# State-space stage: gated projection's weights requested between units, scans of four pole sets in one instruction

**Profile.** One profiled execution on the slowest core, in us unless ns is written; L12 is line 12 of the kernel. 1 busy time (PEld: TensorE's weight loads), 2 busy tenths in 40 slices (PEclk: granted clock), 3 DMA queues, 4 the chain that ended last, 5 costly groups with the idle time before them and its releaser, 6 DMA issues. The chain is left out here.

```text
span 2747.2 us, 30445 instructions
## 1 busy us (share of the span) xinstructions
PE 2647.1 (96%) x11884; PEld 2030.1 (74%) x11884; DVE 1423.5 (52%) x2302; ACT 573.0 (21%) x1074; POOL 934.3 (34%) x766
## 2 busy tenths in 40 slices
PE   8999999999999999999999899999997689999999
PEld 7888888888568888886644556888643544888888
DVE  6444412588746544423498634555562842655521
ACT  2000000332201010002245532222203411222200
POOL 5545331431424444340000223443020833344441
PEclk9999999999999999999999999999998899999999
DMA  7455422221124545421121011223322222222221
GB/s 236 163 169 164 135 84 77 77 76 49 60 64 138 178 161 176 138 85 51 59 64 62 16 47 62 92 92 93 112 50 84 75 81 77 74 81 92 87 86 58
DMA packets 248410, 262.90 MB, mean 96 GB/s; under 512 B 31864, under 2 KB 232908, under 8 KB 248140
## 3 DMA queue, kind: packets, MB, share of 16 engines
q1 hardware_dynamic: 232620, 206.77, 24.0%
q10 hardware_dynamic: 15648, 54.18, 5.8%
HBM read 253.97 MB, written 6.29 MB: 95 GB/s over the span
## 5 line engine op out<-in xcount | busy, mean ns | idle before, releaser
L637 PE MATMUL ps<-hT,ring 128*128 128x256 f32 x2816 | 653.7, 380 | 3.3 <-DVE hT L982 1.2
L637 PEld LDWEIGHTS ps<-hT,ring 128*128 128x128 f32 x2816 | 534.5, 190 | 80.3 <-issue 3.6
L637 PE MATMUL ps<-phase,ring 128*128 128x256 f32 x2112 | 498.6, 379 | 0.5 <-DVE act_t L713 0.4
L565 POOL TENSOR_TENSOR ring<-ring 128x512 f32<-128x512 f32 (+1 forms) x124 | 158.8, 1281 | 924.9 <-DMA ring<-in_ffn_w 442.7
L637 PEld LDWEIGHTS ps<-phase,ring 128*128 128x128 f32 x2112 | 400.4, 190 | 55.2 <-DVE act_t L713 0.8
L693 PE MATMUL ps<-phase,ring 128*128 128x256 f32 x1848 | 400.6, 379 | 1.0 <-issue 1.0
L693 PEld LDWEIGHTS ps<-phase,ring 128*128 128x128 f32 x1848 | 350.6, 190 | 48.8 <-issue 1.4
L719 DVE TENSOR_TENSOR act_t<-u,ps 128x256 f32<-128x256 f32 x176 | 73.4, 421 | 234.3 <-PE ps L637 234.1
L568 POOL TENSOR_TENSOR ring<-ring 128x512 f32<-128x512 f32 (+1 forms) x124 | 191.0, 1540 | 0.0
L570 POOL TENSOR_TENSOR ring<-ring 128x512 f32<-128x512 f32 (+1 forms) x124 | 178.6, 1440 | 0.0
L567 POOL TENSOR_TENSOR ring<-ring 128x512 f32<-128x512 f32 (+1 forms) x124 | 156.7, 1264 | 9.7
(11 more groups left out here) (369 smaller groups left out, 3377.8 us busy)
## 6 DMA issues: line engine op xcount, KB each, us to landing
ring<-in_ffn_w SPq DMA_DIRECT2D x60, 1024.0 KB, 5.4
ring<-in_ffn_w_up SPq DMA_DIRECT2D x44, 1024.0 KB, 5.1
phase<-in_ada_w ACTq DMA_DIRECT2D x64, 512.0 KB, 4.2
ring<-in_w_in SPq DMA_DIRECT2D x19, 1024.0 KB, 5.2
sq<-in_ada_w ACTq DMA_DIRECT2D x32, 512.0 KB, 4.3
ring<-in_attn_w_in SPq DMA_DIRECT2D x14, 1024.0 KB, 5.1
ring<-in_ffn_w_down SPq DMA_DIRECT2D x8, 1408.0 KB, 6.4
ring<-in_ssm_w_glu SPq DMA_DIRECT2D x8, 1024.0 KB, 6.7
```

The lines of the kernel that those rows point to most:

```text
L565: pool.tensor_tensor(s1, a21, a22, ALU.add).then_inc(combined, 1)
L637: mm = pe.matmul(ps[:, 4 * w + bank_of[name], 0:HALF], left[:, c], right[name](c), start=(opens and c == 0), stop=(c == KC // 2 - 1), skip ...
```

**Old kernel.**

- time, median of 3 runs: 2746.49 us (2742.24 to 2750.93)
- the profiled execution: 2749.03 us, span 2747.2 us, granted clock 0.979
- TensorE busy: 2647.1 us (96%)
- VectorE busy: 1423.5 us (52%)
- ScalarE busy: 573.0 us (21%)
- GpSimd busy: 934.3 us (34%)

**Computes.**

```python
def s5_mixer(h, a_re, a_im, log_dt, b_re, b_im, c_re, c_im, d_skip, w_glu):
    u = h.reshape(B, L, N_GROUPS_2, SSM_GROUP)          # 64 groups of 16
    dt = jnp.exp(log_dt)[:, None]
    decay = jnp.exp(a_re * dt)
    ab_re, ab_im = decay * jnp.cos(a_im * dt), decay * jnp.sin(a_im * dt)
    ...
    bu_re = jnp.einsum('blgc,gpc->blgp', u, bb_re)      # 64 states a group
    bu_im = jnp.einsum('blgc,gpc->blgp', u, bb_im)
    _, _, x_re, x_im = lax.associative_scan(_complex_scan_op, (ar, ai, bu_re, bu_im), axis=1)
    y = einsum('blgp,gcp->blgc', x_re, c_re) - einsum('blgp,gcp->blgc', x_im, c_im)
    y = y.reshape(B, L, D) + d_skip * u.reshape(B, L, D)
    g = jax.nn.gelu(y)
    ga, gb = jnp.split(g @ w_glu, 2, axis=-1)
    return ga * jax.nn.sigmoid(gb)
```

**Change tried.** The first four weight loads of the gated projection, which stood ahead of all the stage's moves, are issued one by one behind the stacked copies of units 1 to 4 and the store that follows each; the last four stay behind the moves. The four scans of a unit's real part become one instruction of 512 steps, and so do those of the imaginary part. Its decays are a table of 128 x 512 per unit that GpSimd writes, for all eight units, before its work on unit 0: four multiplications of a tile of ones by the decay, and a memset that puts zero at the first step of each pole set, so that the scan starts anew there. The tables lie in the spare columns of the weight slots. The waits on the scans' semaphore count two to a unit in place of eight.

```diff
--- before.py
+++ after.py
@@ -2695,6 +2695,14 @@
         s_pre = sem("ssm_rotated")
         s_add = sem("ssm_rotated_sum")
         s_scan = sem("ssm_scanned")
+        s_decay = sem("ssm_decays")
+        DECAY_STEPS = 5
+
+        def decays(u):
+
+            at = SLOT_W + (u % 2) * T
+            return ring[:, u // 2, at:at + T]
+
         s_postd = sem("ssm_state_re")
         s_postp = sem("ssm_state_im")
         s_y = sem("ssm_output")
@@ -2705,13 +2713,16 @@
 
         def ssm_glu_loads(sp):
             w = feat(a["ssm_w_glu_2"][0])
-            for b in range(4):
-                if b == 2:
-                    ssm_moves(sp)
-                load_slot(sp, n3 + 2 * b, w[:, :, b * WCOL:(b + 1) * WCOL])
-                load_slot(sp, n3 + 2 * b + 1, w[:, :, D + b * WCOL:D + (b + 1) * WCOL])
-
-        def ssm_moves(sp):
+
+            def load(n):
+                b, half = n // 2, n % 2
+                load_slot(sp, n3 + n, w[:, :, half * D + b * WCOL:half * D + (b + 1) * WCOL])
+
+            ssm_moves(sp, load)
+            for n in range(4, 8):
+                load(n)
+
+        def ssm_moves(sp, load):
 
             def store(c):
                 sp.wait_ge(h_ready, h_before(6) + c + 1)
@@ -2739,6 +2750,8 @@
                         sp.dma_start(stacked[to:to + GC, c % 2, :].rearrange("p (v k) -> p v k", v=4), rows_of[j, i])                            .then_inc(s_stack[c % 2], 16)
                 if c + 2 < KC:
                     store(c + 2)
+                if 1 <= c <= 4:
+                    load(c - 1)
                 if c >= 4:
                     back(c - 4)
             for c in range(KC - 4, KC):
@@ -2917,16 +2930,15 @@
                     if u >= 2:
                         dve.wait_ge(s_postp, 3 * (u - 2) + 2)
                         dve.wait_ge(s_postd, 3 * (u - 2) + 2)
-                    for j in range(4):
-                        decay = par[:, DECAY, 4 * u + j:4 * u + j + 1].to_broadcast([P, NK])
-                        cols = slice(j * NK, (j + 1) * NK)
-                        dve.tensor_tensor_scan(zs[:, 2 * b + n, cols], decay, pre[:, 4 * b + 2 * n, cols], 0.0,
-                                               ALU.mult, ALU.add).then_inc(s_scan, 1)
+                    if n == 0:
+                        dve.wait_ge(s_decay, DECAY_STEPS * (u + 1))
+                    dve.tensor_tensor_scan(zs[:, 2 * b + n, :], decays(u), pre[:, 4 * b + 2 * n, :], 0.0,
+                                           ALU.mult, ALU.add).then_inc(s_scan, 1)
 
             def rotate_back(u):
 
                 b = u % 2
-                dve.wait_ge(s_scan, 8 * u + 8)
+                dve.wait_ge(s_scan, 2 * u + 2)
                 if u >= 1:
                     dve.wait_ge(s_postd, 3 * u)
                 if u >= 2:
@@ -2964,6 +2976,15 @@
             pool.memset(direct_flat, 0.0).then_inc(s_zero, 1)
             ssm_ca(pool, 1, s_cap, s_ca)
 
+        def decays_pool(pool, u):
+
+            x = decays(u)
+            for j in range(4):
+                pool.tensor_scalar(x[:, j * NK:(j + 1) * NK], C("ones"), par[:, DECAY, 4 * u + j:4 * u + j + 1], 0.0,
+                                   ALU.mult, ALU.add).then_inc(s_decay, 1)
+            pool.wait_ge(s_decay, DECAY_STEPS * u + 4)
+            pool.memset(by_pair(x)[:, :, 0:1], 0.0).then_inc(s_decay, 1)
+
         def ssm_pool(pool):
             pool.wait_ge(s_par, 5)
             fraction(pool, 0)
@@ -2971,6 +2992,13 @@
             pool.wait_ge(x_ready, 7 * KC)
             for b in range(2):
                 pool.memset(state[b][:, :, :, 0:1], 0.0).then_inc(s_zero, 1)
+            pool.wait_ge(s_bz, BZ_STEPS)
+            for u in range(SSM_UNITS):
+                if u == 4:
+                    pool.wait_ge(s_dir, 16 * 32)
+                if u == 6:
+                    pool.wait_ge(s_drow, 4)
+                decays_pool(pool, u)
             for u in range(SSM_UNITS + 1):
                 if u < SSM_UNITS:
                     b = u % 2
@@ -2982,7 +3010,7 @@
                     fraction(pool, u + 2)
                 if u >= 1:
                     v, b = u - 1, (u - 1) % 2
-                    pool.wait_ge(s_scan, 8 * v + 8)
+                    pool.wait_ge(s_scan, 2 * v + 2)
                     if v >= 2:
                         pool.wait_ge(s_y, 2 * (v - 1))
                     if v >= 1:
```

**Effect.** Change in run time: -0.29%.

The changed kernel takes 2738.01 us (median of 15 runs, 2734.73 to 2742.25); the kernel before takes 2745.96 us in the runs beside it. The ratio is 0.9971, 95% interval 0.9964 to 0.9978: 8 us faster, where 13.5 were forecast. The profiled execution's span is 2740.4 us.

What follows compares the result with a forecast made beforehand. The state-space stage's chain of waits (DMA, VectorE unit by unit, TensorE's projection) was taken to bound the kernel. Start 7 plus units 6.5 gave 13.5, less up to 1 for GpSimd's tables: 2733 us, range 2725 to 2740.

Steps and rivals of the forecast that it cites:

- the start: Start of the state-space stage: with four weight loads moved behind, unit 0 and all behind it start 7 us sooner.
- the term of the units: State-space units: two wide scans save 1 us in five or six units, 0.5 in two or three, some 6.5 us.
- The tables: GpSimd's decay tables before its first sum: writing takes about 16 us, just fits, priced at 0 to 2 us.
- The other side: Moved loads among stacked copies: each delays the next copy 7 us, 28 lost against 13 gained, 2761 us; slower 0.07.

**Why the prediction was partly right: the start held, the gain of the wide scans was not there.**

**The moved loads are the whole gain.** The prediction put 7 us on the first store of the stage, which waited behind four weight loads of 1 MB: 9.2 us from issue to landing before. After the change it takes 2.0 us, and VectorE's first rotation, which turns the first unit's input by its angles, comes 12.9 us after VectorE's first write of the normed input, in place of 19.9. With the loads moved alone and the narrow scans kept, the kernel took 2738.64 us, 0.9972 of before (0.9961 to 0.9983); the whole change took 2738.01 us, 0.9971 of before (0.9964 to 0.9978). This step was right.

**The step that failed is the term of the units.** The prediction gave the wide scans, two of 512 steps to a unit in place of eight of 128, 6.5 us: 1 us in each of five or six units and 0.5 in the others. With the scans changed alone the kernel took 1.0003 of the time before (0.9993 to 1.0013): they brought nothing. The step took VectorE's saving about rightly: beside angle work two wide scans took 3.3 to 4.3 us where eight narrow ones had taken 5.38. It also saw that GpSimd would be the next limit, as it waited only 0.67 us for the scans. But it counted GpSimd's operations at the lengths they had beside narrow scans. Beside wide ones GpSimd's sums, which complete the rotation of a unit's input, went from a mean of 1.32 to 1.81 us and its angle operations from 453 to 623 ns: 11.8 us more in the stage, 9.6 with its other operations of the units, against 9.7 us that VectorE's scans saved. A unit with angle work, timed from one of GpSimd's sums to the next, went from 11.76 to 12.62 us; the mean of six units went from 11.50 to 11.87, with GpSimd busy 68.95 of the 71.20 us.

**Why GpSimd got slower.** A wide scan that reads its decays and its input from SBUF takes 1.19 us undisturbed and up to 2.23 beside a GpSimd operation; GpSimd's sum takes 1.26 us undisturbed and up to 2.19 beside such a scan. Each then waits for most of the other's length, 0.9 to 1.0 us. With the decay tables of four units in PSUM, so that a scan reads only its input from SBUF, all their scans took 1.19 to 1.21 us, the median sum beside them 1.27, a unit 10.27 us in place of 11.65, and the kernel 2731.15 us, 0.9947 of before (0.9935 to 0.9960). The Trainium skill states this in "SBUF — State Buffer", section "Who interferes with whom": a VectorE instruction with two SBUF inputs contends with a GpSimd instruction that reads SBUF, one with at most one such input does not, outside the modes that use two ports, and whichever starts first blocks the other for the whole instruction. The trace agrees for the scan, with the 1.20 us from PSUM against a median of 2.05 from SBUF in one kernel. Narrow scans also read two operands from SBUF, but there VectorE did most of the waiting: eight took 5.38 us beside the angle work, where 8 x 0.39 = 3.1 is the least, one of them up to 1.51, and GpSimd's median sum stayed at 1.28 us. A sum that met a scan of 0.39 us waited little, as it took 1.40 us at the most.

**GpSimd was the limit.** With its angle work of six units cut to one column for each pole set, a unit fell to 10.25 us and the kernel to 2733.01 us, 0.9949 of before (0.9935 to 0.9963). The cut operations themselves still took 598 ns in the mean, against 623 at 128 columns, as they go on waiting for VectorE; the saving came mostly from the subtraction behind them.

**The tables fitted, as forecast.** GpSimd wrote the eight tables in 13.2 us (2105.76 to 2118.92), less than the 16 assumed, and was idle until the first sum at 2127.18. The start paid nothing for them: from VectorE's first write of the normed input to its first rotation it took 12.9 us with them, and as long with the loads moved alone, where there are none.

**The other side did not come.** The prediction's way to a slower kernel was that each moved load would hold up the next unit's stacked copies by 7 us. With the loads moved alone a unit took 11.50 us, as before, and no store or stacked copy of the units' inputs took over 3.0 us to land. Of the outputs' stores and copies the slowest took 5.6, against 3.4 before, without an effect on the units.

**The sum.** Without the 6.5 us of the units the prediction's 13.5 would have been 7, and the time 2739.5; 2738.0 was measured. That lies inside the 2725 to 2740 us that the prediction allowed, but in part by luck: its upper end stood for table writes that eat half of the start's gain, which did not happen, and it is the missing gain of the units that it covered. Over the stage, from GpSimd's zeroing of the states at its start to the last uninterrupted run of the projection, the traces show:

| kernel | to VectorE's first rotation, us | six units, us | whole stretch, us | time against before |
|---|---|---|---|---|
| before | 26.5 | 69.0 | 123.1 | 1 |
| the change | 20.2 | 71.2 | 118.1 | 0.9971 |
| loads moved alone | 19.1 | 69.0 | 115.4 | 0.9972 |
| scans alone | 26.4 | 69.6 | 122.5 | 1.0003 |
| the change, four tables in PSUM | 19.9 | 62.2 | 109.2 | 0.9947 |
| the change, angle work cut | 18.6 | 61.5 | 107.5 | 0.9949 |

The first column holds a part that no edit touches: up to VectorE's first write of the normed input the stretch took 6.1 to 7.3 us, the longer the lower TensorE's granted clock was there (0.59 in the changed kernel, 0.67 before, 0.76 with the loads alone). So the start gained 7.0 us, not the 6.3 of the column. The traces put the whole change 2.7 us behind the loads alone in the whole stretch, 1.0 of it in that part; the measured times don't resolve the difference, so whether the wide scans cost a little or nothing stays open.

**What to carry to other kernels.**

Before an instruction of VectorE that reads two operands from SBUF is made longer, look at what GpSimd reads beside it: a saving on VectorE is only worth what the partner does not lose, and a partner that waits only 0.67 us for the scans in a unit of 11.8 will be the limit at once. An operand that several scans need can be put into PSUM, where it cost four copies of ScalarE, 0.58 us each, and took the wait away from the scans and from GpSimd's sums beside them. And a large load that nothing needs yet should be issued behind the small transfers that start a stage: 7 us of the stage's start hung on the order of issue alone.

**What the runs showed of the hardware.**

A scan of 128 steps took 0.39 us at the least and one of 512 steps 1.19 us, which gives, as an estimate from these two lengths, (1193 - 390) / 384 = 2.1 ns a step and some 0.12 us for each instruction; by it, merging four scans saves three times 0.12 us. Where a wide scan and a GpSimd operation meet, they take turns by whole instructions: in the changed kernel a scan begun at 2168.79 took 1.21 us, a GpSimd operation begun during it 2.02 (1.18 alone), the next scan, begun during that, 2.13 (1.19 alone), and GpSimd's sum, begun during that scan, 2.19 (1.26 alone). The 1 MB loads landed in 5.5 us in the median when issued one by one among the units' copies, against 9.4 with four issued at once, and the stacked copies in 1.9 us, against 1.8 before.
